# A PEER expert kernel: one ring depth per sequence, narrow strips of weights, and VectorE turns in place of ScalarE copies

## The diff under test

- The ring of layer 1 s has 8 buffers, as layer 0 s, where it had 16 (the 8 others had lain in memory that is free in the last step).
- Indices and weights are turned by VectorE in 32x32 transposes, right behind what made them; ScalarE's copies are gone.
- The strip is cleared once, and each quad writes 128x16 of it where it wrote 128x128; the matmul takes a window of 32 columns that is shifted by the place of the quad in its eight.
- The sums then come out in another order of tokens. After a tile's last quad ScalarE copies them from PSUM to SBUF, TensorE multiplies them with a permutation (8 matmuls), and only then VectorE adds the residual.
- The loop is 4 iterations longer.

```diff
-ROWBUF = {("p", 0): 6, ("s", 0): 8, ("p", 1): 6, ("s", 1): 16}
+ROWBUF = {"p": 6, "s": 8}
...
-            rowbuf = [arena[:, BUF + D * b:BUF + D * (b + 1)] if b < OWN else area(D * (b - OWN), D) for b in range(NB)]
+            rowbuf = [arena[:, BUF + D * b:BUF + D * (b + 1)] for b in range(NB)]
...
+                for q in range(h0 // 2, (h0 + nh) // 2):
+                    cols = slice(32 * q, 32 * q + 32)
+                    nc.vector.transpose(row_noT[t][:, cols], row_no[t][:, cols]).then_inc(sem("no_T"), 1)
...
-            END = quad_at(nt - 1, 31) + 4
+            END = quad_at(nt - 1, 31) + 8
...
-                    dve.wait_ge(sem("v_used"), at("v_used", 32 * (t + 1)))
+                    dve.wait_ge(sem("sum_in"), at("sum_in", t + 1))
...
+                                dve.wait_ge(sem("row_w"), at("row_w", 8 * t + 2 * q + 2))
+                                link(nc.vector.transpose(row_wT[t][:, cols], row_dot[t][:, cols]))
...
-                                nc.vector.tensor_tensor(strip[n % 2], w.to_broadcast([P, 4, 32]),
-                                                        K("eye").rearrange("p (o j) -> p o j", o=1).to_broadcast([P, 4, 32]),
+                                nc.vector.tensor_tensor(strip[n % 2][:, :, 28:32], w.to_broadcast([P, 4, 4]),
+                                                        K("block").rearrange("p (o g) -> p o g", o=1).to_broadcast([P, 4, 4]),
                                                         ALU.mult).then_inc(sem("strip"), 1)
...
-                def quarter_turned(dst, src, q):
-                    cols = slice(32 * q, 32 * q + 32)
-                    for g in range(4):
-                        for j in range(4):
-                            ins = nc.scalar.activation(dst[32 * j:32 * j + 32, 32 * q + 8 * g:32 * q + 8 * g + 8],
-                                                       src[32 * g:32 * g + 32, cols].rearrange("p (m j) -> p j m", j=4)[:, j, :],
-                                                       ACT.Copy)
-                    return ins
...
+                            for c in range(2):
+                                nc.scalar.activation(sums[c], row_acc[c][:, :], ACT.Copy).then_inc(sem("sum_out"), 1)
...
                                         ins = nc.tensor.matmul(row_acc[c][32 * g:32 * g + 32, :],
-                                                               strip[n % 2][:, g, :],
+                                                               strip[n % 2][:, g, 28 - 4 * i:60 - 4 * i],
...
+                            pe.wait_ge(sem("sum_out"), at("sum_out", 2 * t + 2))
+                            for c in range(2):
+                                for g in range(4):
+                                    ins = nc.tensor.matmul(row_acc[c][32 * g:32 * g + 32, :], unmix[:, g, :], sums[c],
+                                                           start=True, stop=True, tile_position=(0, 32 * g))
```

More of the change, by code:

```diff
@@ L104, in shape_constants @@
     parts["quarter"] = p[:, None] % 32 == np.arange(2)[None]
-    parts["eye"] = p[:, None] % 32 == np.arange(32)[None]
+    parts["block"] = p[:, None] // 32 == np.arange(4)[None]
     parts["reverse"] = (p[:, None] // 64 == p[None, :] // 64) & (p[:, None] % 64 == 63 - p[None, :] % 64)
@@ L157, in per_mix @@
     n.update({"chosen": units, "final_tops": units, "final_exp": units, "u_used": rows, "v_used": rows // 4, "strip": rows // 4,
-              "row_gelu": rows // GROUP, "row_w": rows // GROUP, "no_T": 4 * nt, "w_T": 4 * nt,
+              "row_gelu": rows // GROUP, "row_w": rows // GROUP, "no_T": 4 * nt, "sum_out": 2 * nt, "sum_in": nt,
               "peer_res": 2 * nt, "lnf_in": 32, "x_done": nt})
@@ L198, in build @@
         ring = sb("ring", [P, 2, RING])
-        arena = sb("arena", [P, 28416])
+        arena = sb("arena", [P, 28672])
         modT = sb("modT", [P, 32, NSEQ])
@@ L1788, in experts @@
             NROW = P * nt
-            NB = ROWBUF[tag, l]
-            OWN = ROWBUF[tag, 0]
+            NB = ROWBUF[tag]
             units, unit_at, unit_by = UNITS[tag], UNIT_AT[tag], UNIT_BY[tag]
@@ L1804, in experts @@
             STRIP = base + 5 * P * nt
-            strip = [area(STRIP + P * b, P, r="p (g x) -> p g x", g=4) for b in range(2)]
-            BUF = STRIP + 256
-            rowbuf = [arena[:, BUF + D * b:BUF + D * (b + 1)] if b < OWN else area(D * (b - OWN), D) for b in range(NB)]
+            strip = [area(STRIP + 256 * b, 256, r="p (g x) -> p g x", g=4) for b in range(2)]
+            BUF = STRIP + 512
+            rowbuf = [arena[:, BUF + D * b:BUF + D * (b + 1)] for b in range(NB)]
             def tile_cols(v, t):
@@ L1818, in experts @@
             else:
-                TOPS = BUF + OWN * D
+                TOPS = BUF + NB * D
                 CAND, EQ, TOP = TOPS + 1024, TOPS + 1568, TOPS + 3616
-                assert TOP + 768 <= 28416
+                assert TOP + 768 <= 28672
             res_tmp = [(rowbuf[0] if tag == "p" else area(EQ, D))[:, 512 * c:512 * (c + 1)] for c in range(2)]
+            sums = [(rowbuf[1] if tag == "p" else area(EQ + D, D))[:, 512 * c:512 * (c + 1)] for c in range(2)]
+            unmix = ident.rearrange("p (i g) -> p g i", g=4)
             row_max = row_small[:, 4:8]
@@ L1977, in experts @@
             FETCH_NO = {f[1:]: i for i, f in enumerate(FETCH)}
-            def fetched_into(b):
-                return sum(len(range(b, 2 * P * TILES[m[0]], ROWBUF[m])) for m in MIXES[:nth_of(tag, l)] if b < ROWBUF[m])
             def row_here(eng, which, t, k):
                 i = FETCH_NO[which, t, k]
-                eng.wait_ge(sem(f"row_in{i % NB}"), 16 * (fetched_into(i % NB) + i // NB + 1))
+                per = [len(range(b, 2 * NROW, NB)) for b in range(NB)]
+                eng.wait_ge(sem(f"row_in_{tag}{i % NB}"), 16 * (per[i % NB] * l + i // NB + 1))
                 return rowbuf[i % NB]
@@ L2011, in pool_rows @@
                             row_used(pool, i - NB)
-                        elif i >= OWN:
-                            pool.wait_ge(sem("hrow"), at("hrow", 2 * nt))
                         pool.indirect_dma_start(rowbuf[i % NB], None, v_rows if which else u_rows,
                                                 bass.IndirectOffsetOnAxis(ap=offset, axis=0))\
-                            .then_inc(sem(f"row_in{i % NB}"), 16)
+                            .then_inc(sem(f"row_in_{tag}{i % NB}"), 16)
                         i += 1
@@ L2069, in dve_rows @@
                         weigh(v // GROUP - 1)
+                    if v == 40:
+                        for b in range(2):
+                            nc.vector.memset(strip[b], 0.0).then_inc(sem("strip_clear"), 1)
                     for t in range(nt):
+                        for q in range(4):
+                            if v == start_at(t, q) - 3:
+                                cols = slice(32 * q, 32 * q + 32)
+                                dve.wait_ge(sem("row_w"), at("row_w", 8 * t + 2 * q + 2))
+                                link(nc.vector.transpose(row_wT[t][:, cols], row_dot[t][:, cols]))
                         for n in range(32):
@@ L2074, in dve_rows @@
                                     dve.wait_ge(sem("v_used"), at("v_used", 32 * t + n - 1))
+                                else:
+                                    dve.wait_ge(sem("strip_clear"), 2 * (nth_of(tag, l) + 1))
                                 q, i = divmod(n, 8)
-                                if i == 0:
-                                    dve.wait_ge(sem("w_T"), at("w_T", 4 * t + q + 1))
                                 w = row_wT[t][:, 32 * q:32 * q + 32].rearrange("p (c i) -> p c i", c=4)[:, :, i:i + 1]
-                                nc.vector.tensor_tensor(strip[n % 2], w.to_broadcast([P, 4, 32]),
-                                                        K("eye").rearrange("p (o j) -> p o j", o=1).to_broadcast([P, 4, 32]),
+                                nc.vector.tensor_tensor(strip[n % 2][:, :, 28:32], w.to_broadcast([P, 4, 4]),
+                                                        K("block").rearrange("p (o g) -> p o g", o=1).to_broadcast([P, 4, 4]),
                                                         ALU.mult).then_inc(sem("strip"), 1)
-                        if v == quad_at(t, 31) + 2:
+                        if v == quad_at(t, 31) + 5:
                             residual(t)
@@ L2109, in act_rows @@
                             nc.scalar.activation(final(x), final(x), ACT.Exp).then_inc(sem("final_exp"), 1)
[L2110 to L2113, removed]
                     if v >= GROUP + 2 and v % GROUP == 2 and v // GROUP - 1 < NROW // GROUP:
@@ L2120, in act_rows @@
                     for t in range(nt):
[L2121 to L2124, removed]
+                        if v == quad_at(t, 31) + 1:
+                            act.wait_ge(sem("v_used"), at("v_used", 32 * (t + 1)))
+                            if tag == "p":
```

(10 more changed lines are left out.)

## What the kernel has to compute

```python
def blk(xb):
    n = xb.shape[0]
    q = (xb @ wq).reshape(n, PEER_HEADS, 2, PEER_DK // 2)
    s = jnp.einsum('nhpd,hpkd->nhpk', q, keys).astype(jnp.float32)
    ts, ti = lax.top_k(s, PEER_TOPK)
    ...
    fs, fpos = lax.top_k(cand, PEER_TOPK)
    eidx = jnp.take_along_axis(cidx, fpos, axis=-1).reshape(n, PEER_HEADS * PEER_TOPK)
    g = jax.nn.softmax(fs, axis=-1).reshape(n, PEER_HEADS * PEER_TOPK)
    act = jax.nn.gelu(jnp.einsum('nkd,nd->nk', u[eidx], xb).astype(jnp.float32), approximate=False) * g
    return jnp.einsum('nk,nkd->nd', act.astype(xb.dtype), v[eidx])
```

## The kernel as it stood

| quantity | before |
|---|---|
| time, median of 3 runs (lowest to highest) | 4073.9 us (4066.0 to 4091.63) |
| profiled execution: its time / its span | 4073.9 us / 4072.1 us |
| busy: TensorE matmul (PE) | 2788.9 us, 68% |
| busy: VectorE (DVE) | 2154.2 us, 53% |
| busy: GpSimd (POOL) | 1781.7 us, 44% |
| busy: ScalarE (ACT) | 691.2 us, 17% |
| indirect DMA queue (q0) | 829.37 MB, 57.5% of 16 engines |
| chain that ended last | PE 30%, DMA 22%, DVE 20%, POOL 18%, issue 8%, ACT 3% |

### Profiler output for the unedited kernel

The page is one execution under the profiler, slowest core; times in us unless marked ns, Lnnn a source line. Parts: engine busy times, 40 slices in busy tenths (PEclk is TensorE's granted clock), DMA queues, the critical chain, the costliest instruction groups (busy, mean ns, idle before and its releaser), DMA issues.

```text
span 4072.1 us, 53566 instructions
## 1 busy us (share of the span) xinstructions
PE 2788.9 (68%) x21455; PEld 1653.7 (41%) x21455; DVE 2154.2 (53%) x5476; ACT 691.2 (17%) x1992; POOL 1781.7 (44%) x1738
## 2 busy tenths in 40 slices
PE   5869488768898457665766765885788951555466
PEld 1868465446675133221533434653556630001011
DVE  4262475575413786545743237657552269744541
ACT  0231222231111122103111011314111021110000
POOL 1000333434421355666565424243443236777775
PEclk7979698879999668877888887896999975777768
DMA  9506666656685789998789967575567658999997
GB/s 332 203 9 220 148 223 231 240 173 208 216 296 177 294 296 320 350 343 315 252 301 350 356 231 193 211 270 190 195 202 258 238 194 280 354 392 409 394 409 310
DMA packets 346472, 1077.47 MB, mean 265 GB/s; under 512 B 30466, under 2 KB 34696, under 8 KB 346096
## 3 DMA queue, kind: packets, MB, share of 16 engines
q0 software_dynamic: 231168, 829.37, 57.5%
q1 hardware_dynamic: 115056, 244.67, 16.7%
HBM read 1070.25 MB, written 3.67 MB: 264 GB/s over the span
## 4 chain that ended last, share of the span: by engine, by line
PE 30%; DMA 22%; DVE 20%; POOL 18%; issue 8%; ACT 3%; SPq 0%; DVEq 0%; ACTq 0%; POOLq 0%
POOL arena L2014 16%; DMA arena<-in_peer_v,arena 15%; PE ps L2143 7%; DVE arena L2066 5%; PE ps L579 5%; PE ps L1575 2%; DMA arena<-in_peer_u,arena 2%; PE ps L1562 2%; PE ps L1588 2%; DMA ring<-in_w_mod 2%; DMA ring<-in_w_in 2%; PE ps L1671 2%; PE ps L1252 1%; DVE arena L1856 1%; POOL arena L677 1%
## 5 line engine op out<-in xcount | busy, mean ns | idle before, releaser
L2143 PE MATMUL ps<-arena 128*32 128x512 f32 x3072 | 978.3, 748 | 703.9 <-DMA arena<-in_peer_v,arena 576.1
L2066 DVE CUSTOM_DVE_ANT_1 arena<-arena,hT 128x1024 f32<-128x1024 f32 x768 | 928.9, 1223 | 648.1 <-DMA arena<-in_peer_u,arena 639.6
L2014 POOL DMA_INDIRECT arena<-in_peer_u,arena x768 | 822.2, 1071 | 899.9 <-DVE arena L2066 547.1
L2014 POOL DMA_INDIRECT arena<-in_peer_v,arena x768 | 838.1, 1091 | 755.3 <-PE ps L2143 401.3
L2143 PEld LDWEIGHTS ps<-arena 128*32 128x32 f32 x3072 | 163.8, 123 | 1424.5 <-issue 728.9
L579 PE MATMUL ps<-hT,ring 128*128 128x256 f32 (+1 forms) x2496 | 464.5, 346 | 95.3 <-DVE arena L603 82.4
L579 PEld LDWEIGHTS ps<-hT,ring 128*128 128x128 f32 x2496 | 400.0, 202 | 174.5 <-DVE arena L603 86.0
L1562 PE MATMUL ps<-hT,ring 128*128 128x128 f32 (+1 forms) x1536 | 262.6, 331 | 4.9 <-DMA ring<-in_w_in 4.3
L1562 PEld LDWEIGHTS ps<-hT,ring 128*128 128x128 f32 x1536 | 234.1, 193 | 48.0 <-issue 22.8
L2101 ACT ACTIVATE arena<-arena 32x8 f32<-32x8 f32 (+1 forms) x768 | 163.3, 213 | 252.8 <-DVE arena L2030 199.1
L1575 PE MATMUL ps<-arena,ring 128*128 128x128 f32 (+1 forms) x768 | 130.2, 329 | 3.0 <-DMA ring<-in_w_br 3.0
(11 more groups left out here) (335 smaller groups left out, 3596.0 us busy)
## 6 DMA issues: line engine op xcount, KB each, us to landing
ring<-in_w_in SPq DMA_DIRECT2D x60, 2048.0 KB, 12.2
ring<-in_w_mod SPq DMA_DIRECT2D x24, 2048.0 KB, 9.8
ring<-in_w_br SPq DMA_DIRECT2D x12, 2048.0 KB, 10.2
ring<-in_w_out SPq DMA_DIRECT2D x8, 2048.0 KB, 8.0
ring<-in_peer_wq SPq DMA_DIRECT2D x8, 2048.0 KB, 9.7
arena<-in_peer_u,arena POOLq DMA_INDIRECT x768, 6.4
arena<-in_peer_v,arena POOLq DMA_INDIRECT x768, 6.5
ring<-in_w_in SPq DMA_DIRECT2D x4, 1536.0 KB, 12.5
```

The costliest lines, as they stand in the source:

```text
L2014: pool.indirect_dma_start(rowbuf[i % NB], None, v_rows if which else u_rows, bass.IndirectOffsetOnAxis(ap=offset, axis=0))\
L2066: nc.vector.tensor_tensor_reduce(row, row, tile_cols(hT, t), 1.0, 0.0, ALU.mult, ALU.add, row_dot[t][:, k:k + 1]).then_inc(sem("u_used"), 1)
L2143: ins = nc.tensor.matmul(row_acc[c][32 * g:32 * g + 32, :], strip[n % 2][:, g, :], rows[g][:, 512 * c:512 * (c + 1)], start=(n == 0), stop ...
```

## On the chip

Change in run time: +3.4%.

The changed kernel takes 4221.3 us (median of 4 runs, 4205.41 to 4237.29). The kernel before, run beside it, takes 4082.77 us (4066.0 to 4092.35). The ratio is 1.0343 with a 95% interval of 1.0287 to 1.0401: slower by 3.4%, and inside the predicted range.

A forecast was written before the change was run, and what follows sets the result against it. The prediction took layer 1 s, alone at the end, as bound by GpSimd's issue with 16 buffers and a closed loop with 8: 4073.9 + 128 + 20 + 5 - 30 = 4197 us, 4140 to 4240 us in 8 of 10 cases.

The forecast's parts named there:

- The mechanism: Layer 1 s with 8 buffers: issues, last row's landing, remaining matmuls, next issue form a closed loop of 12.5 to 13.7 us.
- What bounds the stage with 16 buffers: Layer 1 s before the change: GpSimd's issue, 10.24 us per four v and four u rows, no wait for a buffer.
- The 51 quads that alternate with u rows: Layer 1 s, 51 of 64 quads: 2.5 us lost on average, about 15 beside VectorE's selection losing less; 128 us in all.
- The last 13 quads, v rows alone: End of layer 1 s: some 1.5 us lost per quad by the same loop, 20 us.
- The copy and permutation at the end: New steps at the end, claimed to add about 5 us.
- the credit of 30 us: Gain credited for ScalarE's 768 copies (163.3 us) and smaller strips (some 40 of 55.4 us), most of it off the path.
- the stronger case against the forecast: Three riding stages: copies and waits hold up the mixer, 163.3 and 40 us return, about 4024 us; over 1% faster: chance 0.04.

## Review

### Why the prediction was right, and which terms were off

**The main cause.** The change is slower because layer 1 s, which runs alone at the end, has 8 row buffers instead of 16. The kernel before with 8 buffers and no other part of the change took 4221.31 us, ratio 1.0329 (1.0299 to 1.0359), against 1.0343 for the whole change; the changed kernel with 16 buffers took 4090.79 us, ratio 1.0009 (0.9991 to 1.0027).

**The mechanism was right.** The prediction said that with 8 buffers the four v rows of a quad fall on the buffers of the quad before, so that issue, landing, the remaining matmuls and the next issue form a closed loop, and put its period at 12.5 to 13.7 us, after layer 0 s, which has that depth. (A quad is four v rows that TensorE uses together.) The quads of the last stage came 12.81 us apart, from 10.27 us before (means of quads 32 to 50). Read from the single records of the traces, the turns from one quad's first issue to the next one's, quads 32 to 50, consist of these terms (means in us):

| kernel | first to last v issue | last v row's landing | matmuls left | to the next v issue | sum |
|---|---|---|---|---|---|
| changed, 8 buffers | 4.17 | 6.24 | 2.07 | 0.33 | 12.81 |
| before, with 8 buffers | 4.21 | 6.43 | 2.07 | 0.33 | 13.04 |
| changed, v and u rows in turn | 7.48 | 6.44 | 3.26 | 0.41 | 17.59 |

In all of these turns the next quad's first issue came only after the matmuls. That it is a loop and not only a smaller number of transfers in flight was shown by fetching the v rows in turn with the u rows: with the same 8 buffers the spacing rose to 17.59 us and the time to 4448.09 us (one execution). With 10 buffers in the changed kernel only two v rows of a quad have to wait for the quad before, and the spacing was back at 10.60 us.

**What bounds the stage with 16 buffers was told by half.** The prediction named GpSimd's issue. Its issues do follow each other after 0.30 us without a wait for a buffer, but the same stretch shows a DMA share of 1.02 at 403 GB/s. Both stand at their limit there, and no run tells which of them would yield first.

**The 51 quads that alternate with u rows were sized too high**, at 2.5 us each, 128 us. Quads 16 to 31 and 32 to 50 did lose 2.35 and 2.54 us each. But the first 16, beside VectorE's selection, stood 12.45 us apart already before and lost 0.67 us each. The spacings sum to 0.67 x 15 + 2.35 x 15 + 2.54 x 18 = 91 us, and the two between these groups grew by 2.8 and 2.3 us, which makes 96 us.

**The start of the stage was missing from the sum.** From the first issue to the first v row it took 93.6 us instead of 72.7 us, 21 us more: with 16 buffers GpSimd could fetch up to 16 u rows ahead of VectorE while that was still selecting. With 8 buffers and nothing else changed it took 95.6 us, with 16 buffers in the changed kernel 72.7 us, so the ring makes this too. In this stretch GpSimd waited 36.4 us for the dot products to free a buffer, and 11.6 us before. With 10 buffers it took 91.1 us, so the 18 us between 10 and 16 buffers lie here in the main. This missing term makes up for part of the error before.

**The last 13 quads, v rows alone,** were put at 20 us. They stood 6.46 us apart instead of 5.16 us, 16 us over 12 spacings. **The copy and permutation at the end** were put at 5 us; from the start of the copy to the residual they took 3.2 us (4196.14 to 4199.29 us).

At the end of layer 1 p the same two steps cost more, and the sum left that out: VectorE starts the selection of layer 1 s only behind that residual. GpSimd's wait before the first u row of layer 1 s (the kernel before, then the changed kernel):

```profile
3325.24 0.93 POOL L2014 DMA_INDIRECT arena<-in_peer_u,arena  x1 [36.71 <-DVE arena L1942]
...
3343.94 0.94 POOL L2013 DMA_INDIRECT arena<-in_peer_u,arena  x1 [47.30 <-DVE arena L1943]
```

It is 47.2 to 47.3 us in all four kernels with the new copy and permutation and 36.7 us in both without, 10.6 us more. Between the last quad's matmuls and the permutation (3301.92 and 3312.38 us in the changed kernel) TensorE ran other matmuls of the next sequence, lines 1671 and 1685. From the last v row to the next sequence's first u row the two handovers before that one grew by some 2 and 4 to 5 us.

**The failed step is the credit of 30 us** for ScalarE's copies and the smaller strips. With 16 buffers put back into the changed kernel, this credit and the 5 us for copy and permutation should have shown as about 4061 us (4085.9 + 5 - 30); it took 4090.79 us. ScalarE did 155 us less work (691.2 to 535.9 us), but its GELU line waited 691.4 us for VectorE instead of 522.0 us: idle time only changed its place. The three stages that ride along were no shorter: from first u row to last v row they took 2646 to 2665 us together in the four kernels with the other parts and 2656 to 2662 us in the two without. Nor is there a sign of the stronger case against the forecast, that all 163.3 and 40 us come back and the time ends near 4024 us. The strips fell from 55.4 to 32.9 us and not by some 40, since an eighth of the elements took 172 ns where the whole had taken 289 ns. GpSimd's waits for free buffers stayed at 551.9 us (547.1 us before) for u rows and 404.5 us (401.3 us) for v rows.

**The sum.** The last stage grew by 132 us where 153 us were forecast, and no credit shows against it: the measured loss is 138.5 us (4221.3 - 4082.77), the forecast 123 us. The errors went both ways: the quads were put too high, the start and the handovers were left out, and a credit was counted that did not show. That the total came this close is in part luck.

**What stays open.** In the profiled execution of the changed kernel the last stage began 18.7 us later (3343.94 against 3325.24 us). With 16 and 10 buffers in the changed kernel it began at 3342.07 and 3338.57 us, with the reordered fetches, which act only after that point, at 3327.28 us. Executions of the same code up to that point thus differ by 16.7 us. The 10.6 us of the handover stand out of this spread, as they are the same in every trace; whether the other parts give some of it back elsewhere is not shown. Their net cost with 16 buffers is the ratio of 1.0009, an interval of about -4 to 11 us. The two profiled executions lie 155 us apart (4229.06 and 4073.9 us) and the medians 138.5 us, so single traces are no measure of the total to better than some 17 us.

### What to carry to other kernels

A ring's depth is not only a number of transfers in flight. Write down which consumer frees the buffer that each fetch waits for; where a group of rows is freed at once and its first successor falls on the same buffers, issues, landing and consumption add up to one period, and it has to be compared with the producer's own pace. Two buffers beyond that point were worth 113 us here, the next six 18 us, most of it at the start of the stage. A step put at a stage's end costs what its engine runs ahead of it too: copy and permutation took 3.2 us at the end of the kernel and delayed the next stage by 10.6 us where other matmuls stood before them. Work taken off an engine that waits for others anyway comes back as idle time of that engine.

### What the runs showed of the hardware

In these traces the landing time of a 512 KB gather falls little when the DMA engines are no longer full. In the stretch from 3600 to 3750 us its median was 6.6 us in the kernel before and 7.8 us in the changed kernel with 16 buffers, both at a DMA share of 1.02; 6.3 us in the changed kernel, at 0.93; and still 6.1 us with the reordered fetches, at 0.67. So the loop keeps its longest term, 6.2 to 6.4 us, when fewer bytes are moved.

The Trainium skill's page "DMA: Bandwidth & Descriptors", section "Anatomy of one DMA — SWDGE (gpsimd) path", fits one transfer at about 2.0 us plus its bytes divided by 436e3 bytes per us, which gives an estimate of 3.2 us for 524288 bytes. The landings here are longer, 4.0 us at the least in the changed kernel and 6.0 us at the median of its v rows; the measurement decides. Other rows are in flight beside them, so no run here shows such a transfer alone.

GpSimd's 0.93 us for an issue, as at 3869.63 us in the changed kernel, are not the transfer: the row it fetched landed 6.50 us after the start of the issue. The Trainium skill says so too, on the page "Perfetto Trace Analysis", section "DMA Instruction — SWDGE (GPSIMD)": the reported end is that of descriptor generation. The trace agrees (0.93 us busy, 6.50 us to the landing).

With the reordered fetches the granted clock of TensorE fell to 0.59 in that stretch, a mean between its two levels of 1.2 and 2.4 GHz, from 0.76 in the changed kernel; the trace has 141 matmul records in these 150 us instead of 192. The matmuls left after the last landing took 3.26 us on average in the last stage instead of 2.07 us, which is the largest part of the period's excess over what was expected; that the lower clock alone makes it is not shown.
